# Rows of the maxima and one small result stored from ScalarE's queue, and two pieces of work moved by a unit

## The chip, the cores and the metric

The kernel runs on the 8 cores of one Trainium2 chip. Each core has five engines with an instruction stream each: TensorE (PE; its weight loads are shown as PEld), VectorE (DVE), ScalarE (ACT), GpSimd (POOL) and SyncE (SP). DMAs are issued by the stream of one of these engines and run beside it. The engines wait for each other by semaphores alone, which the program writes out by hand. The cores do not exchange data. The metric is the device time of the slowest core in microseconds.

## The reference

One layer of a streaming encoder runs for two groups: 2048 new frames (the prompt) and 32 frames of a running stream (the sample) with 2048 cached keys and values. The input is normalised, and one projection of it gives a short gated convolution (mixer A), queries, keys, values and forget logits for 8 heads of 64 (mixer B), and two gates for the merge:

```
y_A = B * causal_depthwise_conv3(C * x_A) * silu(z_A)
y_B = attention(q, k, v; logit[t,s] += sum_{s<j<=t} log f_j, s <= t) * silu(z_B)
y   = LayerNorm(ALPHA * h + W_out(sigmoid(g_A) * P_A(y_A) + sigmoid(g_B) * P_B(y_B)))
```

The outputs are y, k, v, the forget logs and the last convolution rows, for both groups. All of it is float32; the kernel splits each operand of a matmul into a high and a low part and adds three products (the function `three`, lines 668 to 670).

## The kernel before

**The work of a core.** Every core computes keys and values of all frames, but the queries, gates and outputs of an eighth of them: 256 prompt frames and 4 sample frames. The order is written out by hand in one block for each engine. First come keys and values in 8 chunks. Then the own projections follow in 34 tiles (q, mixer A, z_B) with the scores of the cached keys between them (`in_tile`, `cache_scores`). Then attention runs in 64 units, 8 for each head (unit u is head u // 8, group u % 8 of 256 keys). The merge gates and the cached values are spread over the units as filling (`PARTS_AT`). At the end come two more projections, the output tiles and the last normalisation.

**A unit on PE.** The loop calls `logits(u)` (lines 903, 904 and 906), then pieces of the maxima of a later head (`MAX_AT`, `max_piece`, line 849), then a part of a gate tile or of the cached values (lines 821 and 822), then `weigh(u - 2)`, the product of probabilities and values, and, where `NEG_AT` says so, `turn_neg` (line 856). ACT takes the exponentials of unit u twice (lines 1232 and 1235), and DVE makes their low part (`low_p`, line 1613), for which `weigh(u)` waits. `logits(u)` waits until the exponentials of unit u - 3 are done.

**The maxima.** The softmax subtracts a bound for each query block: the maximum over six pieces of keys (`MAX_CHUNKS`). PE computes a piece into one bank, and DVE reduces it (`read_max`, lines 1507 and 1510). `max_piece` waits until DVE has read the piece before, as there is one bank. On DVE the pieces of unit u stand ahead of `low_p(u)`, and the weight splits of that unit (`low_w`, line 1358) behind it. When all six are read, DVE forms the negative maximum as a high and a low row (`whole_max`, lines 1517 to 1523), PE turns it (`turn_neg`), ACT copies the 4 x 128 result to SBUF (`read_neg`, line 1171), and POOL sends two DMAs of 1 KB each into the last two rows of `q_main` of that head (`load_q_rows`, line 1822). `logits` of the head's first unit waits for them (`q_rows`). Head 0 is done ahead of the units and so are the first four pieces of head 1. Head 1's last two stand in units 0 and 1 and its turn in unit 2. For a head h from 2 on the turn stands in unit 8 * (h - 1) + 3.

**Weights.** SP loads each weight tile (line 509), ACT makes the high part (line 1075), DVE the low part. In the units a tile is split as soon as its slot is free (`SPLIT_AT`), on ACT behind the exponentials and behind `read_neg`.

**The end.** y of the prompt is turned into rows in two halves n of 128 frames. DVE applies the mean and the gain (line 1762), and the inverse deviation and the shift (line 1768), and SP stores 512 columns at a time (line 661). The 4 sample frames stay as columns: PE sums them for mean and variance (lines 1034 and 1049), ACT copies the sums (lines 1297 and 1299), POOL centres, squares, adds EPS (line 1934), raises to -1/2 (1936), multiplies by that (1938) and by the gain (1942), adds the shift (1944). PE turns the result (1052), ACT copies it (1301), and SP stores it (line 657) between the two halves of y of the prompt. SP then waits for the landing of the stores (line 664), and all engines meet.

Of the kernel before, what the change touches and what calls it, by code (L numbers as in the profile page):

```python
# [15 lines left out]
F32 = mybir.dt.float32  # L16
F32R = mybir.dt.float32r
BF16 = mybir.dt.bfloat16
ALU = mybir.AluOpType
ACT = mybir.ActivationFunctionType  # L20
# [3 lines left out]
P = 128  # L24
D = 1024
KT = D // P
# [4 lines left out]
H = 8  # L31
HD = 64
# [7 lines left out]
SOWN = DEC // CORES  # L40
# [8 lines left out]
EPS = 1e-5  # L49
# [31 lines left out]
NG = NB // 2  # L81
# [2 lines left out]
NM = len(MAX_CHUNKS)  # L84


MAX_AT = {0: [(1, 4)], 1: [(1, 5)]}
for _h in range(2, H):
    for _i in range(NM):
        MAX_AT[NG * (_h - 2) + 5 + _i] = [(_h, _i)]  # L90
NEG_AT = {2: 1} | {NG * (h - 1) + 3: h for h in range(2, H)}


def last_unit(m):
# [73 lines left out]
def build(nc, x, ln_in, w_tiles, w_f, b_f, conv_w, cache_logf, ln_out, ln_out_cols, keep, phantom, halo_keep,  # L168
# [10 lines left out]
    def sem(name):  # L179
        held.append(nc.alloc_semaphore(name=name))  # L180
        return held[-1]

    def sb(name, shape, at, dt=F32):
        size = 2 if dt == BF16 else 4
        for n in shape[1:]:
            size *= n
        assert base + at + size <= 224 * 1024, (name, base + at + size)
        return nc.alloc_sbuf_tensor_at(f"sb_{name}", list(shape), dt, offset=base + at)
# [12 lines left out]
    def keep_sb(name, shape, dt=F32):  # L201
        n = 2 if dt == BF16 else 4
        for w in shape[1:]:
            n *= w
        at = top[0]
        top[0] += (n + 31) // 32 * 32
        return sb(name, shape, at, dt)
# [30 lines left out]
    neg_rows = [keep_sb(f"neg_rows{i}", [4, P], F32R) for i in range(2)]  # L238
# [48 lines left out]
    def later(name, shape, dt=F32):  # L287
        nonlocal at
        n = 2 if dt == BF16 else 4
        for w in shape[1:]:  # L290
            n *= w
        out = sb(name, shape, at, dt)
        at += (n + 31) // 32 * 32
        return out
# [10 lines left out]
    qm = later("q_main", [HR, H, OWN], F32R)  # L305
# [33 lines left out]
    def temp(name, shape, dt=F32):  # L339
# [3 lines left out]
        for w in shape[1:]:  # L343
# [19 lines left out]
    ln_cols = sb("ln_out_columns", [P, 2, KT], ks_at + 4 * ATT + 12 * P)  # L363
# [20 lines left out]
    y_row = sb("y_sample_rows", [KT * SOWN, P], st_at + 4 * P)  # L384
    s_mean, s_var, s_rstd = (sb(f"sample_{n}", [P, SOWN], st_at + 8 * P + 32 * i)
                             for i, n in enumerate(("mean", "var", "rstd")))
    y_cols, y_cen, y_sq = (sb(f"sample_{n}", [P, KT, SOWN], st_at + 8 * P + 96 + 4 * KT * SOWN * i)
                           for i, n in enumerate(("y", "centred", "squares")))
# [15 lines left out]
    mean_bank, row_bank = bank[3], bank[4]  # L404
# [28 lines left out]
    km_ones, qm_ones = sem("km_ones"), sem("qm_ones")  # L433
    km_in, ks_in, v_in = [sem(f"km_in{i}") for i in range(3)], [sem(f"ks_in{i}") for i in range(2)], \
        [sem(f"v_in{i}") for i in range(2)]
    max_done, max_read, max_step, neg_turned, neg_read = (
        sem(s) for s in ("max_done", "max_read", "max_step", "neg_turned", "neg_read"))
    k_copied = sem("k_copied")
    q_rows = [sem(f"q_rows{i}") for i in range(2)]
# [5 lines left out]
    late_in, osm_done, fold_done, ysm_done, ybs_hi, ybs_lo = (  # L445
        sem(s) for s in ("late_in", "osm_done", "fold_done", "ysm_done", "ybs_hi", "ybs_lo"))
    m_step, mx_hi, mx_lo, y_part, y_done, y_turned = (
        sem(s) for s in ("m_step", "mx_hi", "mx_lo", "y_part", "y_done", "y_turned"))
    o_stats, o_aggr, o_var, o_rstd, o_gained, o_done, y_out = (
        sem(s) for s in ("o_stats", "o_aggr", "o_var", "o_rstd", "o_gained", "o_done", "y_out"))  # L450
# [3 lines left out]
    s_kept, s_moment, s_read, s_calc, s_turned, s_out = (  # L454
        sem(s) for s in ("s_kept", "s_moment", "s_read", "s_calc", "s_turned", "s_out"))
# [39 lines left out]
    def _(sp):  # L495
# [127 lines left out]
        for u in range(UNITS):  # L623
            h, g = divmod(u, NG)
# [27 lines left out]
        for m in range(N_IN + TAIL - 1, N_W - TAIL):  # L652
            load_w(W_KV + RAW_NEXT[m])
        for n in range(2):
            if n:
                sp.wait_ge(s_out, 1)
                sp.dma_start(y_sample, y_row[:, :]).then_inc(y_out, 16)
            for half in range(2):
                cols = slice(512 * half, 512 * half + 512)
                sp.wait_ge(o_done, 2 * n + half + 1)  # L660
                sp.dma_start(y_prompt[n * P:(n + 1) * P, cols], y_out_sb[n][:, cols]).then_inc(y_out, 16)
# [11 lines left out]
    def _(pe):  # L673
# [161 lines left out]
        def max_piece(h, i):  # L835

            u = NM * h + i
            a, c = MAX_CHUNKS[i]
            if i == 0:
                pe.wait_ge(km_in[h % 3], 32 * (h // 3 + 1))  # L840
            if u == 0:
                pe.wait_ge(q_moved, 96 * QT)
                pe.wait_ge(qm_ones, 1)
                pe.wait_ge(f_lo, 3)
            else:
                pe.wait_ge(max_read, u)
            if i == 0 and h:
                pe.wait_ge(neg_read, h)
            pe.matmul(max_bank[:, 0:SB], qm[0:HD + 2, h, a * P:(a + 1) * P], km[h % 3][0:HD + 2, c * SB:(c + 1) * SB],  # L849
                      start=True, stop=True).then_inc(max_done, 1)  # L850
# [73 lines left out]
        for u in range(UNITS + 2):  # L924
            h, g = divmod(u, NG)
            if u < UNITS:
                logits(u)
                for what in MAX_AT.get(u, []):
                    max_piece(*what)
# [5 lines left out]
            if u >= 2:  # L935
                weigh(u - 2)
            if u in NEG_AT:
                turn_neg(NEG_AT[u])

# [108 lines left out]
        for i in range(KT):  # L1048
            last = pe.matmul(mean_bank[:, 2 * SOWN:3 * SOWN], mean_w[:, :], y_sq[:, i, :], start=(i == 0), stop=(i == KT - 1))  # L1049
        last.then_inc(s_moment, 1)  # L1050
        pe.wait_ge(s_calc, 7)
        pe.transpose(row_bank[0:KT * SOWN, 0:P], y_cen[:, :, :].rearrange("p i t -> p (i t)"), eye[:, :]).then_inc(s_turned, 1)

    @block.scalar
    def _(act):
# [111 lines left out]
        def read_neg(h):  # L1167
            act.wait_ge(neg_turned, h + 1)
            if h >= 2:
                act.wait_ge(q_rows[h % 2], 32 * (h // 2))  # L1170
            act.activation(neg_rows[h % 2][:, :], neg_bank[0:4, 0:P], ACT.Copy).then_inc(neg_read, 1)

        def evict(m):
            kind, j = KINDS[m]
# [79 lines left out]
        for u in range(UNITS + 2):  # L1254
            h, g = divmod(u, NG)
# [4 lines left out]
            if h and g == (4 if h % 2 else 2):  # L1260
                copy_o(h - 1)
            if u in NEG_AT:
                read_neg(NEG_AT[u])
            for m in SPLIT_AT.get(u, []):
# [31 lines left out]
        act.wait_ge(s_moment, KT)  # L1296
        act.activation(s_mean[:, :], mean_bank[:, 0:SOWN], ACT.Copy).then_inc(s_read, 1)
        act.wait_ge(s_moment, KT + 1)
        act.activation(s_var[:, :], mean_bank[:, 2 * SOWN:3 * SOWN], ACT.Copy).then_inc(s_read, 1)
        act.wait_ge(s_turned, 1)  # L1300
        act.activation(y_row[:, :], row_bank[0:KT * SOWN, 0:P], ACT.Copy).then_inc(s_out, 1)

    @block.vector
    def _(dve):
# [332 lines left out]
        for u in range(UNITS + 2):  # L1637
            h, g = divmod(u, NG)
            for what in MAX_AT.get(u, []):
                read_max(*what)  # L1640
            if u < UNITS:
                low_p(u)
            for hh_, i in MAX_AT.get(u, []):
                if i + 1 == NM:
# [127 lines left out]
    def _(pool):  # L1772
# [43 lines left out]
                               ck_past_d[i].rearrange("(t h) q -> h t q", h=H)).then_inc(ck_s_in, 16)  # L1816
                pool.dma_start(rows[:, PAST:SKEYS], ck_new_d[i]).then_inc(ck_s_in, 16)

        def load_q_rows(h):
            pool.wait_ge(neg_read, h + 1)  # L1820
            for i in range(2):
                pool.dma_start(qm[HD + 2 + i:HD + 3 + i, h, :].bitcast(F32).rearrange("a (t q) -> a t q", q=P),
                             neg_rows[h % 2][2 * i:2 * i + 2, :].bitcast(F32)).then_inc(q_rows[h % 2], 16)

        def copy_k(h):
            pool.wait_ge(km_in[h % 3], 32 * (h // 3 + 1))
            if h >= 2:
# [3 lines left out]
        def store_sums(h):  # L1831

            pool.wait_ge(o_copied, h + 1)
            pool.dma_start(sums_d[h:h + 1, :], oh[h % 2][HD:HD + 1, :]).then_inc(sums_out[h % 2], 16)
            if h % 2:
                if h >= 5:
                    pool.wait_ge(yb_lo, h // 2 - 1)
                pool.dma_start(opair[h // 2 % 2][HD:P, :], oh[1][0:HD, :]).then_inc(osh_in, 16)
# [54 lines left out]
                pool.wait_ge(km_ones, i)  # L1893
            pool.memset(km[i][HD:HR, :].bitcast(F32), 1.0).then_inc(km_ones, 1)
        copy_k(0)
        load_q_rows(0)
        copy_k(1)
        load_q_rows(1)
        for h in range(H):
            if h + 2 < H:  # L1900
                copy_k(h + 2)
                if h % 2:
                    store_sums(h)
                load_q_rows(h + 2)
                if h % 2 == 0:
                    store_sums(h)
                spread_sums(h)

        pool.wait_ge(km_ones, 3)
# [20 lines left out]
        pool.tensor_tensor(y_sq[:, :, :], y_cen[:, :, :], y_cen[:, :, :], ALU.mult).then_inc(s_calc, 1)  # L1930
        pool.wait_ge(o_var, 1)
        pool.tensor_tensor(rstd3[:, :], var3[:, :], power[:, :].broadcast_to([P, 2]), ALU.pow).then_inc(o_rstd, 1)
        pool.wait_ge(s_read, 2)
        pool.tensor_scalar(s_var[:, :], s_var[:, :], EPS, None, ALU.add).then_inc(s_calc, 1)
        pool.wait_ge(s_calc, 3)
        pool.tensor_tensor(s_rstd[:, :], s_var[:, :], power[:, :].broadcast_to([P, SOWN]), ALU.pow).then_inc(s_calc, 1)
        pool.wait_ge(s_calc, 4)
        pool.tensor_tensor(y_cen[:, :, :], y_cen[:, :, :], per_token(s_rstd), ALU.mult).then_inc(s_calc, 1)
        pool.wait_ge(late_in, 32)
        gain_c, shift_c = (ln_cols[:, i, :].unsqueeze(2).broadcast_to([P, KT, SOWN]) for i in range(2))  # L1940
        pool.wait_ge(s_calc, 5)
        pool.tensor_tensor(y_cen[:, :, :], y_cen[:, :, :], gain_c, ALU.mult).then_inc(s_calc, 1)
        pool.wait_ge(s_calc, 6)
        pool.tensor_tensor(y_cen[:, :, :], y_cen[:, :, :], shift_c, ALU.add).then_inc(s_calc, 1)

    ctx.close()
# [104 lines left out]
```

## Time and profile before

The kernel takes 530.32 us (median of 3 runs, 529.46 to 532.17). The profiled execution took 534.42 us, with a span of 532.6 us on core 6, the slowest.

| engine | busy us | share | instructions |
|---|---|---|---|
| PE | 503.5 | 95% | 4043 |
| PEld | 482.6 | 91% | 4043 |
| DVE | 350.7 | 66% | 684 |
| ACT | 217.5 | 41% | 441 |
| POOL | 118.9 | 22% | 202 |

The spans of the eight cores lie between 521.4 and 532.6 us. A busy PE in the table is not PE at its peak, since matmuls are pipelined and their ends are modelled. The clock that the throttle granted to PE has two levels, 1.2 and 2.4 GHz, shown as 0.50 and 1.00. An idle time that ends at an instruction is shown behind it with what released it.

### The profile page before, as it was taken

To read this page: it belongs to the slowest core of one execution; us is meant where nothing else is said; L and a number is where in the kernel's file an instruction comes from. 1 tells how busy PE (TensorE), PEld (TensorE's weight loads), DVE (VectorE), ACT (ScalarE), POOL (GpSimd) and SP (SyncE) were. 2 spreads that over 40 slices of the span, in tenths; PEclk is the share of its full clock that TensorE was granted. 3 is DMA by queue.
4 is the path that set the end of the run, shared out by engine and by line. 5 is a ranking of instruction groups with operands and counts; after the bars stand their busy time and mean duration, and the time that the engine had idled before them with its cause. 6 is when DMAs were issued, how large, how long until landed. Compare 5 with 4: busy or idle time off the path is not lost. (4 is left out here: it accounts for less than half of the span.)

```text
span 532.6 us, 10287 instructions; the slowest of 8 cores (521.4 to 532.6 us)
## 1 busy us (share of the span) xinstructions
PE 503.5 (95%) x4043; PEld 482.6 (91%) x4043; DVE 350.7 (66%) x684; ACT 217.5 (41%) x441; POOL 118.9 (22%) x202
## 2 busy tenths in 40 slices
PE   6998999999999999989999998999999997999981
PEld 2998999999999999989998998999999975899981
DVE  5895656465665744147798876666886875879644
ACT  4632213133322233144555554556465564666200
POOL 1041322222221413057810200121133131000103
PEclk9999999999999999989999997999999997899995
DMA  7849595959687574999999976448866898456002
GB/s 222 299 65 155 158 101 156 151 175 189 135 133 123 104 99 77 161 230 261 249 303 256 339 214 162 126 133 237 223 181 188 241 195 265 156 205 198 1 2 80
DMA packets 51596, 92.53 MB, mean 174 GB/s; under 512 B 8174, under 2 KB 34246, under 8 KB 50524
## 3 DMA queue, kind: packets, MB, share of 16 engines
q1 hardware_dynamic: 49372, 89.28, 70.0%
q0 software_dynamic: 2176, 2.60, 2.2%
q8 instruction: 32, 0.52, 0.5%
q14 instruction: 16, 0.13, 0.1%
HBM read 70.34 MB, written 19.72 MB: 169 GB/s over the span
## 5 line engine op out<-in xcount | busy, mean ns | idle before, releaser
L668 PE MATMUL bank<-sb_own_h_hi,sb_w_hi 128*128 128x260 f32 (+1 forms) x320 | 94.7, 296 | 0.0
L1358 DVE TENSOR_TENSOR sb_w_lo<-sb_w_raw,sb_w_hi 128x1024 fp32r<-128x1024 f32 x64 | 78.1, 1221 | 23.9 <-ACT sb_w_hi L1075 23.8
L669 PE MATMUL bank<-sb_own_h_lo,sb_w_hi 128*128 128x260 f32 (+1 forms) x320 | 93.1, 291 | 0.0
L670 PE MATMUL bank<-sb_own_h_hi,sb_w_lo 128*128 128x260 f32 (+1 forms) x320 | 93.1, 291 | 0.0
L668 PE MATMUL bank<-sb_wv_hi,sb_h_hi 128*128 128x256 f32 (+3 forms) x272 | 79.6, 293 | 2.4 <-DVE sb_h_lo L1365 2.4
L670 PE MATMUL bank<-sb_wv_hi,sb_h_lo 128*128 128x256 f32 (+3 forms) x272 | 77.9, 286 | 0.0
L669 PE MATMUL bank<-sb_wv_lo,sb_h_hi 128*128 128x256 f32 (+3 forms) x272 | 77.6, 285 | 0.0
L1075 ACT ACTIVATE sb_w_hi<-sb_w_raw 128x1024 fp32r<-128x1024 f32 x64 | 67.8, 1059 | 21.2 <-PE bank L670 15.9
L668 PE MATMUL bank<-sb_h_hi,sb_wk_hi 128*128 128x256 f32 (+1 forms) x256 | 73.0, 285 | 1.8 <-DVE sb_h_lo L1365 1.8
L669 PE MATMUL bank<-sb_h_lo,sb_wk_hi 128*128 128x256 f32 (+1 forms) x256 | 73.7, 288 | 0.0
L670 PE MATMUL bank<-sb_h_hi,sb_wk_lo 128*128 128x256 f32 (+1 forms) x256 | 73.3, 286 | 0.0
L669 PEld LDWEIGHTS bank<-sb_own_h_lo,sb_w_hi 128*128 128x128 f32 x320 | 61.9, 193 | 1.8
L668 PEld LDWEIGHTS bank<-sb_own_h_hi,sb_w_hi 128*128 128x128 f32 x320 | 62.2, 194 | 0.4 <-DVE sb_w_lo L1358 0.2
L670 PEld LDWEIGHTS bank<-sb_own_h_hi,sb_w_lo 128*128 128x128 f32 x320 | 61.9, 193 | 0.0
L668 PEld LDWEIGHTS bank<-sb_wv_hi,sb_h_hi 128*128 128x128 f32 (+1 forms) x272 | 51.0, 188 | 3.2 <-DVE sb_h_lo L1365 2.8
L668 PEld LDWEIGHTS bank<-sb_h_hi,sb_wk_hi 128*128 128x128 f32 x256 | 49.4, 193 | 2.0 <-DVE sb_h_lo L1365 2.0
L669 PEld LDWEIGHTS bank<-sb_wv_lo,sb_h_hi 128*128 128x128 f32 (+1 forms) x272 | 51.1, 188 | 0.2
L670 PEld LDWEIGHTS bank<-sb_wv_hi,sb_h_lo 128*128 128x128 f32 (+1 forms) x272 | 51.0, 187 | 0.2
L1107 ACT ACTIVATE sb_v_own<-bank 32x256 f32<-32x256 f32 x34 | 12.8, 376 | 90.9 <-DMA d_values_lo<-sb_v_stage_lo 58.6
L669 PEld LDWEIGHTS bank<-sb_h_lo,sb_wk_hi 128*128 128x128 f32 x256 | 49.1, 192 | 0.0
L670 PEld LDWEIGHTS bank<-sb_h_hi,sb_wk_lo 128*128 128x128 f32 x256 | 48.8, 191 | 0.0
L1232 ACT ACTIVATE sb_probs_hi<-bank 128x512 fp32r<-128x512 f32 (+3 forms) x64 | 26.3, 411 | 50.9 <-PE bank L906 50.1
(268 smaller groups left out, 1181.3 us busy)
## 6 DMA issues: line engine op xcount, KB each, us to landing
sb_w_raw<-w_tiles SPq DMA_DIRECT2D x67, 512.0 KB, 8.3
sb_x<-x SPq DMA_DIRECT2D x16, 512.0 KB, 7.5
d_values_hi<-sb_v_stage_hi SPq DMA_DIRECT2D x8, 528.0 KB, 8.8
d_values_lo<-sb_v_stage_lo SPq DMA_DIRECT2D x8, 528.0 KB, 13.0
sb_values_hi<-d_values_hi SPq DMA_DIRECT2D x8, 528.0 KB, 7.4
sb_values_lo<-d_values_lo SPq DMA_DIRECT2D x8, 528.0 KB, 8.9
sb_k_main<-d_keys_hi SPq DMA_DIRECT2D x8, 512.0 KB
sb_k_cross<-d_keys_lo SPq DMA_DIRECT2D x8, 512.0 KB, 8.5
```

What stands on the lines that cost most here:

```text
L668: pe.matmul(out, w[0], x[0], start=first, stop=False)
L669: pe.matmul(out, w[0], x[1], start=False, stop=False)
L670: return pe.matmul(out, w[1], x[0], start=False, stop=last)
L1075: act.activation(to, of[:, :, :], ACT.Copy).then_inc(w_hi, 1)
L1107: act.activation(vown[t % 2][o, half * ATT // 2:(half + 1) * ATT // 2], of[o], ACT.Copy)
L1232: act.activation(high, logit, ACT.Exp).then_inc(p_hi, 1)
L1358: dve.tensor_tensor(lo, raw_of(n)[0][:, :, :], hi.bitcast(F32), ALU.subtract).then_inc(w_lo, 1)
```

## The change

Four edits. The two DMAs of the negative maxima are issued by ACT, right behind its copy of the rows, and POOL's `load_q_rows` goes (POOL's copies of keys and stores of sums then follow each other without a wait for ACT). The pieces (1, 4) and (1, 5) of head 1 move from units 0 and 1 to units 1 and 2, and its turn from unit 2 to unit 3. The store of `y_row` moves from SP to the end of ACT's stream. In the sample's normalisation EPS is added by ACT's copy of the variance, and the multiplication by the gain stands ahead of the wait for that copy.

```diff
-MAX_AT = {0: [(1, 4)], 1: [(1, 5)]}
+MAX_AT = {1: [(1, 4)], 2: [(1, 5)]}
...
-NEG_AT = {2: 1} | {NG * (h - 1) + 3: h for h in range(2, H)}
+NEG_AT = {3: 1} | {NG * (h - 1) + 3: h for h in range(2, H)}
@@ sync
         for n in range(2):
-            if n:
-                sp.wait_ge(s_out, 1)
-                sp.dma_start(y_sample, y_row[:, :]).then_inc(y_out, 16)
             for half in range(2):
@@ tensor, the last turn
-        pe.wait_ge(s_calc, 7)
+        pe.wait_ge(s_calc, 6)
@@ scalar, read_neg
             act.activation(neg_rows[h % 2][:, :], neg_bank[0:4, 0:P], ACT.Copy).then_inc(neg_read, 1)
+            if h == 0:
+                act.wait_ge(qm_ones, 1)
+            act.wait_ge(neg_read, h + 1)
+            for i in range(2):
+                act.dma_start(qm[HD + 2 + i:HD + 3 + i, h, :].bitcast(F32).rearrange("a (t q) -> a t q", q=P),
+                              neg_rows[h % 2][2 * i:2 * i + 2, :].bitcast(F32)).then_inc(q_rows[h % 2], 16)
@@ scalar, the end
-        act.activation(s_var[:, :], mean_bank[:, 2 * SOWN:3 * SOWN], ACT.Copy).then_inc(s_read, 1)
+        act.activation(s_var[:, :], mean_bank[:, 2 * SOWN:3 * SOWN], ACT.Copy, bias=EPS).then_inc(s_read, 1)
         act.wait_ge(s_turned, 1)
         act.activation(y_row[:, :], row_bank[0:KT * SOWN, 0:P], ACT.Copy).then_inc(s_out, 1)
+        act.wait_ge(s_out, 1)
+        act.dma_start(y_sample, y_row[:, :]).then_inc(y_out, 16)
@@ gpsimd
-        def load_q_rows(h):
-            pool.wait_ge(neg_read, h + 1)
-            for i in range(2):
-                pool.dma_start(qm[HD + 2 + i:HD + 3 + i, h, :].bitcast(F32).rearrange("a (t q) -> a t q", q=P),
-                             neg_rows[h % 2][2 * i:2 * i + 2, :].bitcast(F32)).then_inc(q_rows[h % 2], 16)
...
         copy_k(0)
-        load_q_rows(0)
         copy_k(1)
-        load_q_rows(1)
         for h in range(H):
             if h + 2 < H:
                 copy_k(h + 2)
-                if h % 2:
-                    store_sums(h)
-                load_q_rows(h + 2)
-                if h % 2 == 0:
-                    store_sums(h)
+                store_sums(h)
                 spread_sums(h)
...
         pool.tensor_tensor(rstd3[:, :], var3[:, :], power[:, :].broadcast_to([P, 2]), ALU.pow).then_inc(o_rstd, 1)
+        pool.wait_ge(late_in, 32)
+        gain_c, shift_c = (ln_cols[:, i, :].unsqueeze(2).broadcast_to([P, KT, SOWN]) for i in range(2))
+        pool.wait_ge(s_calc, 2)
+        pool.tensor_tensor(y_cen[:, :, :], y_cen[:, :, :], gain_c, ALU.mult).then_inc(s_calc, 1)
         pool.wait_ge(s_read, 2)
-        pool.tensor_scalar(s_var[:, :], s_var[:, :], EPS, None, ALU.add).then_inc(s_calc, 1)
-        pool.wait_ge(s_calc, 3)
         pool.tensor_tensor(s_rstd[:, :], s_var[:, :], power[:, :].broadcast_to([P, SOWN]), ALU.pow).then_inc(s_calc, 1)
         pool.wait_ge(s_calc, 4)
         pool.tensor_tensor(y_cen[:, :, :], y_cen[:, :, :], per_token(s_rstd), ALU.mult).then_inc(s_calc, 1)
-        pool.wait_ge(late_in, 32)
-        gain_c, shift_c = (ln_cols[:, i, :].unsqueeze(2).broadcast_to([P, KT, SOWN]) for i in range(2))
         pool.wait_ge(s_calc, 5)
-        pool.tensor_tensor(y_cen[:, :, :], y_cen[:, :, :], gain_c, ALU.mult).then_inc(s_calc, 1)
-        pool.wait_ge(s_calc, 6)
         pool.tensor_tensor(y_cen[:, :, :], y_cen[:, :, :], shift_c, ALU.add).then_inc(s_calc, 1)
```

## Rows read from the trace of the kernel before

**Rows 1.** The cores: span and mean granted clock of PE.

```profile
core 4: 528.8 us, clock 0.977
...
core 6: 532.6 us, clock 0.968
core 7: 532.2 us, clock 0.971
```

**Rows 2.** Timeline, core 6, 515 to 533: start us, us, engine, line, operation.

```profile
521.77 0.65 POOL L1934 TENSOR_SCALAR sb_sample_var<-sb_sample_var 128x4 f32<-128x4 f32 x1 [1.27 <-ACT sb_sample_var L1299]
...
522.50 1.05 POOL L1936 TENSOR_TENSOR sb_sample_rstd<-sb_sample_var,sb_small 128x4 f32<-128x4 f32 x1
523.57 1.40 DVE L1768 SCALAR_TENSOR_TENSOR sb_y<-sb_y,sb_small,sb_out_shift 128x512 f32<-128x512 f32 x2
...
524.55 0.52 POOL L1942 TENSOR_TENSOR sb_sample_centred<-sb_sample_centred,sb_ln_out_columns 128x32 f32<-128x32 f32 x1
525.15 0.24 POOL L1944 TENSOR_TENSOR sb_sample_centred<-sb_sample_centred,sb_ln_out_columns 128x32 f32<-128x32 f32 x1
...
526.17 0.33 SPq L657 DMA_DIRECT2D y_sample<-sb_y_sample_rows  x1
526.54 0.90 SPq L661 DMA_DIRECT2D y_prompt<-sb_y  x2
```

**Rows 3.** Waits of SP, core 6, 500 to 540: total us, times, longest.

```profile
SPq L664 <- DMA y_prompt<-sb_y: 1.9, 1, 1.9
```

**Rows 4.** Timeline, core 6, around the last head's rows.

```profile
437.08 0.27 ACT L1171 ACTIVATE sb_neg_rows<-bank 4x128 fp32r<-4x128 f32 x1 [0.40 <-PE bank L856]
...
437.64 1.03 POOL L1822 DMA_DIRECT2D sb_q_main<-sb_neg_rows  x2 [1.69 <-ACT sb_neg_rows L1171]
...
440.30 0.78 DVE L1613 TENSOR_TENSOR sb_probs_lo<-sb_probs,sb_probs_hi 128x192 fp32r<-128x192 f32 x2
...
441.87 0.21 PE L668 MATMUL bank<-sb_probs_hi,sb_values_hi 128*66 128x96 f32 x1
...
446.18 0.35 PE L903 MATMUL bank<-sb_q_main,sb_k_main 68*128 68x256 f32 x1 [3.81 <-DMA sb_q_main<-sb_neg_rows]
```

**Rows 5.** Line 1822 on core 7, 434 to 440: who waited, and landings.

```profile
  PE bank L903: 2.0, 1
...
DMA to landing us min/median/max: 5.7/5.8/5.9
```

**Rows 6.** Timeline, core 7, units 1 and 2.

```profile
322.44 0.37 PE L903 MATMUL bank<-sb_q_main,sb_k_main 68*128 68x224 f32 x1 [0.18 <-DVE sb_ya_b L1566]
...
324.61 0.50 PE L849 MATMUL bank<-sb_k_main,sb_q_main 66*128 66x512 f32 x1 [1.41 <-DVE sb_piece_max L1510]
...
326.04 1.23 DVE L1358 TENSOR_TENSOR sb_w_lo<-sb_w_raw,sb_w_hi 128x1024 fp32r<-128x1024 f32 x1 [0.26 <-ACT sb_w_hi L1075]
326.04 0.26 PE L903 MATMUL bank<-sb_q_main,sb_k_main 68*128 68x192 f32 x1
...
327.18 0.69 DVE L1510 CUSTOM_DVE_ANT_0 bank<-bank,sb_masks_b 128x512 f32<-128x512 f32 x1
...
328.93 0.27 PE L856 MATMUL bank<-sb_eye,sb_neg_max 128*4 128x128 f32 x1 [0.77 <-DVE sb_neg_max L1523]
```

**Rows 7.** Timeline, core 6, unit 12's low part and its use.

```profile
351.56 0.43 DVE L1613 TENSOR_TENSOR sb_probs_lo<-sb_probs,sb_probs_hi 128x256 fp32r<-128x256 f32 x1 [1.36 <-ACT sb_probs L1235]
...
356.12 0.22 PE L668 MATMUL bank<-sb_probs_hi,sb_values_hi 128*66 128x128 f32 x1
```

**Rows 8.** Line 1822 on core 6: landings of all sixteen.

```profile
DMA to landing us min/median/max: 1.6/4.8/7.8
```

**Rows 9.** Stretch of core 6: busy by engine, PEclk, DMA share, GB/s.

```profile
324.00:328.00 4.00, 3.85 (x17) 3.72 (x18) 3.21 (x8) 2.60 (x6) 0.00 (x0) 0.50 0.47 98
```

**Rows 10.** Stretches of core 7, the same columns.

```profile
444.00:448.00 4.00, 4.00 (x25) 3.49 (x24) 3.14 (x4) 2.50 (x5) 0.21 (x1) 0.50 0.65 195
448.00:452.00 4.00, 4.00 (x25) 3.40 (x25) 3.46 (x5) 2.86 (x6) 0.00 (x0) 0.69 0.39 131
```

## The prediction, made before the changed kernel ran

> **What bounds the kernel now.** I read the cores first, then PE's waits, then the timeline around each wait that the diff touches, and the last 15 us as a timeline. The slowest cores are 6 and 7, within 0.4 us of each other [rows 1], so a gain counts only where both have it. From about 324 us to the end of attention PE is the bound: ACT and DVE sit between its units with time to spare, and PE waits for others at few places. Three of them lie in the reach of this change.
>
> At the end, y_sample's store stands on SP's queue ahead of y_prompt's second half. The second half is computed by 524.97 (the two DVE instructions of L1768 start at 523.57 and take 1.40), but SP issues y_sample at 526.17 and the second half at 526.54 [rows 2]. SP then waits 1.9 us for the landing [rows 3], and the closing steps of SP follow.
>
> At the start of the last head, PE waits for that head's rows of maxima: 3.81 us on core 6 until 446.18 [rows 4], 2.0 us on core 7 [rows 5]. At the start of attention, unit 1 waits 1.41 us on core 7 until DVE has read the piece before (L849 at 324.61), and turn_neg(1) waits another 0.77 us (L856) [rows 6].
>
> **The tail.** Sums on core 6's own clock. The store of y_sample leaves SP, so SP issues the second half's two stores as each is ready, the last at about 525.05. Now the last one is issued at about 526.99 (two in 0.90 us from 526.54) and lands at 527.44 + 1.9 = 529.34, so 2.35 us after its issue [rows 2, 3]. After: 525.05 + 2.35 = 527.40, a gain of 1.95 us, in every core, since nothing of it depends on the core.
>
> The rival for the end is y_sample itself. Its chain on POOL loses two steps. The addition of EPS goes into ACT's copy: L1934 starts at 521.77, its follower L1936 at 522.50, so 0.73 us. The multiplication by the gain moves ahead of the wait for the variance: L1942 starts at 524.55, its follower L1944 at 525.15, so 0.60 us. POOL is idle for 1.27 us ahead of L1934, which covers the 0.52 us moved there; without that cover the 0.52 us would come back [rows 2]. The row is then ready 1.33 us earlier, and ACT issues at about 524.85 what SP issued at 526.17. If it takes the 2.35 us of the larger store it lands at 527.2, beside y_prompt. ACT does nothing else by then. I take 1.95; the low end is 1.5 (y_sample half a microsecond later on ACT's queue), the high end 2.0.
>
> **The rows of maxima on ACT's queue.** Per head it removes two issues from POOL (1.03 us for two) and adds two to ACT, behind a wait for ACT's own copy. POOL has idle time around them and gains nothing that anyone waits for. Copies of keys and stores of sums that stood behind the wait on POOL may go out earlier, and I price that at nothing. No issue from ACT is in the trace. The nearest rows are SP's 0.33 us (L657) and POOL's 0.52 us, so ACT is held for 0.66 to 1.03 us per head [rows 2, 4].
>
> Queued behind it are the next unit's exponentials, a gate's eviction and a weight split. In head 2 the low part of unit 12's probabilities is done at 351.99 and PE takes it at 356.12, a slack of 4.1 us [rows 7]. The tightest place is the last head: DVE ends two low parts at 441.08, the first at about 440.7, and PE takes that one at 441.87 [rows 4]. A hold of 1.03 us fits into 1.2 us. Price: 0, with 0.5 us as the upper end there.
>
> What can be won is the wait of the last head. ACT needs no hop to POOL (copy ends 437.35, POOL starts at 437.64), which is 0.3 us. The landing is open: POOL's sixteen took 1.6, 4.8 and 7.8 us (least, median, most) [rows 8]. Core 6's last took 7.8, core 7's 5.9 [rows 4, 5]. The bounds are no change at all and the whole wait. I take the median of 4.8 for ACT: core 6 gets 3.0 + 0.3 = 3.3 of its 3.8 us, core 7 gets 1.1 + 0.3 = 1.4 of its 2.0.
>
> The page DMA: Bandwidth & Descriptors of the Trainium skill (Specifications) puts the first byte of a hardware-issued DMA about 0.4 us before a software-issued one; no row of this trace shows it. With that alone core 7 would get an estimated 0.7 us in place of 1.4, and the sum would be smaller by 0.7.
>
> **Head 1's pieces a unit later.** This removes the 1.41 us wait in unit 1, and a larger one comes due. The order on core 7 [rows 6]: logits(1) runs 322.44 to 323.20. A piece and a part of the gate tile take 1.43 us (324.61 to 326.04). From 326.04 to 328.16 (0.77 before L856) PE does logits(2), a part, and the first weighing, 2.12 us.
>
> In the new order PE does logits(1), piece (1,4), which finds its bank free, the part, and logits(2) of some 0.6 us: 323.20 + 1.43 + 0.6 = 325.2. Now piece (1,5) needs DVE to have read (1,4). Before, DVE read it while it waited for the first exponentials. In the new order that read belongs to unit 1, behind unit 0's low part and the weight split L1358 (326.04 to 327.27). It stands where L1510 of piece (1,5) stands now, at 327.18, and ends near 327.95. PE waits 2.75 us, then does piece (1,5) of 0.33 us and the remaining 1.52 us. It is at 329.8 where it was at 328.93 (turn_neg's own wait is gone): 0.9 us later. The rows of head 1 leave a unit later too, about 2 us, and are needed at unit 8, some 8 us after.
>
> PE's clock makes this worse or not. After the same 1.4 us wait, core 6 ran at 0.50 granted (1.2 GHz of 2.4) from 324 to 328 [rows 9]; core 7 did not fall. The longer wait should bring core 7 down as well. Four microseconds at half cost 2.0, and a part of the stretch now passes while PE waits, so I take 1.0 for core 7 and nothing new for core 6. The bounds are 0 and 3.25 (core 7's own stretch behind the last head's wait: 4.0 us at 0.50 and 2.5 us' worth in the slice at 0.69, 6.5 us at half) [rows 10]. So 1.9 on core 7, 0.9 on core 6.
>
> The Trainium skill's TensorE: Matmul & The Clock Gate (Why this matters for your kernels) warns of idle gaps between bursts of matmuls as what puts the clock back to half. Core 6's row agrees with it, core 7's pace does not. [...]
>
> **Sum.** Core 7: 532.2 - 1.95 - 1.4 + 1.9 = 530.75. Core 6: 532.6 - 1.95 - 3.3 + 0.9 = 528.25. The slowest core goes from 532.6 to 530.75, so -1.85 us. The profiled execution took 534.42 us (span 532.6 and 1.8 around it); the median of the runs is 530.32, and I carry the difference over unscaled: 528.5 us, 0.35% faster. Half a percent, 2.65 us, is about what a measurement can tell from no change (527.67 to 532.97).
>
> **Rivals.** (1) The last head's wait goes whole and the half-clock stretch behind it too. Core 7: 1.95 + 1.95 + 3.25 - 1.9 = 5.25 off. Then core 4 (528.8) sets the end at 528.8 - 1.95 + 1.9 = 528.75, so -3.85: 526.5 us. For it: landings of 1.6 us exist [rows 1, 5, 8, 10]. Against it: transfers are dense there, and DVE's low part of unit 55 is late as well.
>
> (2) The rows land no sooner, since it is the crowd of transfers that makes them slow, not the queue. Core 7: -1.95 - 0.3 + 1.9; core 6: -1.95 - 0.3 + 0.9. The slowest is 531.85, so -0.75: 529.6 us. For it: POOL's landings differ by five times with the same issue [rows 8]. The Trainium skill's DMA: Bandwidth & Descriptors (SWDGE vs HWDGE vs iDMA) says that all issuing engines' DMAs run on the same 16 engines and interleave. That is this rival.
>
> (3) The wait for piece (1,4) puts core 7 at half for the full 6.5 us: 0.9 + 3.25 in place of 1.9, so 533.0 against 532.6: 530.7 us. For it: core 7's stretch has that length after a 2.0 us wait [rows 5, 10]. Against it: core 7 did not fall here before.
>
> (4) Slower: ACT is held by an issue for as long as the transfer takes, 4.8 us. It decides from 1.2 us of hold in the last head and from 4.1 us in the others. Then the last head waits 3.6 us and five more 0.7 each, 7.1 us, against 1.85 won: +5.2, 535.5 us. For it: no issue of ACT's is in the trace. Against it: SP issues y_prompt's stores 0.5 us apart while the transfers take 2.35 [rows 2, 3].
>
> That the kernel doesn't do what the diff says has no opening: all of these stores have one issuer.
>
> **Chances.** Forecast 0.42 (own range 527.2 to 530.2); (1) 0.34, (2) 0.12, (3) 0.06, (4) 0.06. The range 525.4 to 532.0 reaches through (1) to (3) and leaves (4) and the far end of (1) out. Faster by over 0.5%: (1) and 0.04 of the forecast, 0.38. Slower: (4), and 0.04 from (3) and (2), 0.10. Within: 0.52.
>
> **What would show it.** SP issues y_prompt's second half right behind the DVE instructions of L1768, not some 2 us later, and no longer waits for ACT's row. PE's wait for the last head's rows at 0.5 us or less on cores 6 and 7. A new PE wait of about 2.75 us ahead of L849 in unit 2, DVE as its releaser, with PEclk at 0.5 behind it on most cores. ACT's issues under 0.6 us each, and no PE wait for L1613 in units 12 to 52. The prediction is wrong if the piece waits no longer than 1.4 us, if the last head's wait is unchanged, or if y_sample lands last.

## The result, and the profile of the changed kernel

The changed kernel takes 536.36 us (median, 534.73 to 537.76) against 530.32: 1.0100 of before, 95% interval 1.0069 to 1.0131. It is slower by 1%, where 528.5 and 0.35% faster were predicted, and lies outside the range of 525.4 to 532.0. Timed again beside the experiments it stands at 1.0057 (1.0035 to 1.0079), so it is slower both times, by half a percent to one.

The cores first (span, mean granted clock; the same view as [rows 1]):

```profile
core 0: 525.3 us, clock 0.985
core 1: 536.0 us, clock 0.970
...
core 4: 531.5 us, clock 0.976
...
core 6: 529.8 us, clock 0.982
core 7: 530.9 us, clock 0.973
```

Cores 6 and 7, for which the sum was made, did get shorter, by 2.8 and 1.3 us. Core 1 went from 526.4 to 536.0. Which core is the slowest differs between executions, so from here on I read means over the eight cores of a profiled execution: 526.8 us before, 530.7 after.

Two stretches carry the difference. From ACT's copy of head 0's rows to its copy of head 7's (L1171 before, L1168 after) the mean grows from 132.75 to 138.54 us, 5.8 more. From there to the end it falls from 94.4 to 92.8.

PE's waits on core 1 from 300 to 460 us (releaser: total us, times, longest):

```profile
PE bank L846 <- DVE sb_piece_max L1515: 6.0, 6, 2.9
PE bank L665 <- DVE sb_probs_lo L1618: 1.2, 1, 1.2
PE bank L900 <- DMA sb_q_main<-sb_neg_rows: 1.2, 1, 1.2
```

Before, the same view of core 1 has `PE bank L849 <- DVE sb_piece_max L1510: 2.0, 2, 1.4`. L846 is `max_piece`, L849 of before. The wait of 2.9 is the one that was forecast for unit 2. Of the other five (0.5 to 0.9 each), one was there before. The timeline of the longest of them, in unit 14:

```profile
352.21 0.27 ACT L1168 ACTIVATE sb_neg_rows<-bank 4x128 fp32r<-4x128 f32 x1 [0.75 <-PE bank L853]
352.51 1.17 ACTq L1173 DMA_DIRECT2D sb_q_main<-sb_neg_rows  x2
353.78 0.38 ACT L1235 ACTIVATE sb_probs_hi<-bank 128x256 fp32r<-128x256 f32 x1 [1.30 <-issue]
...
354.85 1.07 ACT L1072 ACTIVATE sb_w_hi<-sb_w_raw 128x1024 fp32r<-128x1024 f32 x1
...
355.95 1.23 DVE L1363 TENSOR_TENSOR sb_w_lo<-sb_w_raw,sb_w_hi 128x1024 fp32r<-128x1024 f32 x1 [1.06 <-ACT sb_w_hi L1072]
...
357.10 0.69 DVE L1515 CUSTOM_DVE_ANT_0 bank<-bank,sb_masks_b 128x512 f32<-128x512 f32 x1
...
357.90 0.50 PE L846 MATMUL bank<-sb_k_main,sb_q_main 66*128 66x512 f32 x1 [0.88 <-DVE sb_piece_max L1515]
```

ACT issues two DMAs in 1.17 us and stands still for 1.30 ("issue": it waits for nothing else). The exponentials, the weight split, DVE's low part of the weights and DVE's reading of the piece follow each other, each behind the last, and PE's next piece waits for that reading. The same place before, on the same core:

```profile
343.67 0.27 ACT L1171 ACTIVATE sb_neg_rows<-bank 4x128 fp32r<-4x128 f32 x1 [0.75 <-PE bank L856]
344.11 0.38 ACT L1232 ACTIVATE sb_probs_hi<-bank 128x256 fp32r<-128x256 f32 x1 [0.18 <-PE bank L906]
...
348.04 0.14 DVE L1510 DVE_READ_ACCUMULATOR2_ANT sb_piece_max<- 128x1 f32 x1
...
348.32 0.48 PE L849 MATMUL bank<-sb_k_main,sb_q_main 66*128 66x512 f32 x1
```

DVE is done at 348.18 and PE begins at 348.32: 0.14 us to spare, with no wait on show. From ACT's copy to this piece it was 4.65 us and is 5.69.

The end, counted from the start of the small DVE instruction that stands ahead of both halves (L1757 before, L1762 after) to the end of the span (the closing stretch from here on): 13.23 us before, 10.93 after, means over the eight cores. The closing step of each engine (DRAIN: ns min/median/max, start us), core 0, before and then after:

```profile
L1946 DVEq DRAIN  x1: 1326/1326/1326, 518.7 to 518.7; - x1
L1946 POOLq DRAIN  x1: 5850/5850/5850, 520.1 to 520.1; - x1
...
L1946 SPq DRAIN  x1: 13/13/13, 524.6 to 524.6; - x1
```

```profile
L1937 POOLq DRAIN  x1: 5105/5105/5105, 518.5 to 518.5; - x1
...
L1937 SPq DRAIN  x1: 13/13/13, 522.5 to 522.5; - x1
```

Before, SP is through at 524.6 and POOL at 526.0; after, 522.5 and 523.6. The engines meet behind POOL both times, not behind SP's landing.

### The profile page after: what moved, and what is told of

It is laid out like the page before. It is cut to its first block and busy times, and to the rows that moved or that the text cites. A ratio compares the mean times of both kernels' runs of the same rounds, so it can differ in the third digit from the quotient of the medians.

```text
span 536.0 us, 10287 instructions; the slowest of 8 cores (525.3 to 536.0 us)
## 1 busy us (share of the span) xinstructions
PE 504.5 (94%) x4043; PEld 481.4 (90%) x4043; DVE 349.2 (65%) x684; ACT 217.1 (41%) x441; POOL 109.8 (20%) x185
## 5 line engine op out<-in xcount | busy, mean ns | idle before, releaser
L1363 DVE TENSOR_TENSOR sb_w_lo<-sb_w_raw,sb_w_hi 128x1024 fp32r<-128x1024 f32 x64 | 79.7, 1246 | 28.2 <-ACT sb_w_hi L1072 27.9
L1618 DVE TENSOR_TENSOR sb_probs_lo<-sb_probs,sb_probs_hi 128x512 fp32r<-128x512 f32 (+3 forms) x64 | 35.8, 561 | 18.2 <-ACT sb_probs L1238 17.7
```

Of the source, the lines that this page charges most:

```text
L1363: dve.tensor_tensor(lo, raw_of(n)[0][:, :, :], hi.bitcast(F32), ALU.subtract).then_inc(w_lo, 1)
L1618: dve.tensor_tensor(pl[u % 3][:, 0:w], p32[u % 2][:, 0:w], ph[u % 3][:, 0:w].bitcast(F32), ALU.subtract)\
```

## The experiments

**Each part alone.** Three kernels take one part of the change each, and a fourth all but the moved pieces.

```diff
 rows on ACT + the end, pieces back in place
-MAX_AT = {1: [(1, 4)], 2: [(1, 5)]}
-NEG_AT = {3: 1} | ...
+MAX_AT = {0: [(1, 4)], 1: [(1, 5)]}
+NEG_AT = {2: 1} | ...
```

The end alone:

> The kernel before with the two edits of the end alone (the store of y_row from ACT, EPS in ACT's copy and the gain ahead of the variance); rows from POOL and head 1's pieces in units 0 and 1 as before. My theory: the end was read rightly, 1.95 us go, so 528.4 us, 0.996 of before. Rival: y_sample itself lands last from ACT's queue and takes the gain back, 530.3 us. In the trace: SP issues y_prompt's second half right behind the DVE instructions of L1768.

Pieces alone:

> The kernel before with head 1's pieces in units 1 and 2 and its turn in unit 3 alone; rows from POOL, the end as before. Theory 1 (both causes): PE's wait for piece (1,5) in unit 2 is 2.9 us as in the changed kernel, and PE runs at half its clock behind it on all cores: 0.9 us and up to 3.25 us more, so 533 us (1.005). Rival 2 (the held ACT is all of the loss): the piece wait only takes the place of the two waits before it, 531 us (1.001). Rival 3 (the pieces are all of the loss): 6 us and more, 538 us (1.015).

Rows on ACT alone:

> The kernel before with the rows of the maxima issued by ACT alone; pieces and the end as before. Theory 1 (both causes): each head's issue holds ACT 1.3 us, the exponentials, the low parts and the reading of the second piece of the next-but-one unit come late by as much, and PE waits 0.5 to 0.9 us at L849 in units 6, 14, 22, 30, 38 and perhaps 46, 3.2 us in all, less some 0.7 us won in the last head: 532.8 us (1.005). Rival 2 (the held ACT is all of the loss): 538 us (1.015). Rival 3 (the pieces are all of the loss): 529.6 us (0.999).

All but the pieces:

> The changed kernel with head 1's pieces back in units 0 and 1 and its turn in unit 2; the rows from ACT's queue and the edits of the end stay. Theory 1 (both causes): 1.95 us less than the kernel with the rows alone, 530.9 us (1.001). Rival 2 (the held ACT is all of the loss): 536 us (1.011). Rival 3 (the pieces are all of the loss): 527.7 us (0.995).

| kernel | time of before (95%) | head 0's copy to head 7's, us | closing stretch, us |
|---|---|---|---|
| before | 1 | 132.75 | 13.23 |
| the end alone | 0.9978 (0.9944 to 1.0012) | 132.59 | 12.25 |
| pieces alone | 1.0057 (1.0030 to 1.0084) | 135.09 | 13.23 |
| rows on ACT alone | 1.0011 (0.9974 to 1.0048) | 134.96 | 11.93 |
| all but the pieces | 1.0031 (1.0001 to 1.0062) | 135.12 | 11.05 |
| all (first profile, both timings) | 1.0100, 1.0057 | 138.54 | 10.93 |

(The two columns on the right are means over eight cores of the profiled execution.) Neither loss is alone. The moved pieces cost 2.3 us of attention and the rows on ACT 2.2; both rivals that give everything to one of them fall. The rows on ACT alone are no slower in the timing than can be told from no change, since 1.3 us come back in the closing stretch, which I had not expected of that kernel. The end alone gave 0.98 us in the trace, half of what I expected; its timing cannot be told from no change. All but the pieces was expected at 1.001 and came out at 1.0031; its closing stretch is 0.9 us shorter than with the rows on ACT alone, but the timing does not show that gain.

The pieces' 2.3 us, in the kernel with the pieces alone, on core 7 (stretches of 4 us: busy by engine, PEclk, DMA share, GB/s):

```profile
322.00:326.00 4.00, 2.51 (x10) 2.41 (x11) 3.49 (x10) 1.14 (x3) 0.00 (x0) 0.61 0.63 145
326.00:330.00 4.00, 4.00 (x23) 3.98 (x22) 0.49 (x1) 1.05 (x3) 0.00 (x0) 0.53 0.88 257
330.00:334.00 4.00, 4.00 (x39) 3.94 (x38) 2.10 (x3) 2.30 (x6) 1.00 (x2) 1.00 0.08 29
```

Around the wait of 2.9 us and behind it the clock is at its lower level: PE does 10 matmuls in the stretch that holds the end of the wait and 23 in the next, instead of 39. Adding up (1 - PEclk) over all stretches of attention gives a mean of 2.56 us lost with the pieces moved, 1.07 before, so by this estimate 1.5 of the 2.3 us are the clock and the rest the wait. Core 3 bears it out: PE waits the same 2.9 us there, but PEclk stays at 1.00, and from copy to copy it needs 132.9 us where the other seven need 134.5 to 135.7. So the expected fall "on all cores" came on seven.

The parts do not quite add up to the whole in attention: 2.2 + 2.3 = 4.5 against 5.8 (5.1 in the second profile). One reason shows in the waits: with both, PE also waits at the piece of unit 6 (0.52 us at 339.15 on core 1), since head 1's rows are now issued in unit 3, close ahead of the pieces of units 5 and 6. With the rows alone they go in unit 2, and unit 6 has no wait. What is left of the difference, 0.8 us in the first profile and next to nothing in the second, is not explained.

**Does the length of ACT's issue make the waits?**

```diff
-            for i in range(2):
-                act.dma_start(qm[HD + 2 + i:HD + 3 + i, h, :]..., neg_rows[h % 2][2 * i:2 * i + 2, :]...)
+            for i in range(4):
+                act.dma_start(qm[HD + 2 + i // 2:HD + 3 + i // 2, h, P * (i % 2):P * (i % 2) + P]..., neg_rows[h % 2][i:i + 1, :]...)
```

> The kernel before with the rows issued by ACT, as four DMAs per head instead of two; pieces and end as before. Theory (ACT stands still for the issue): 0.57 us per DMA, 2.4 to 2.6 us per head instead of 1.3. From the first copy of rows to the last one is 132.7 us before and 135.0 with two DMAs per head; with four it should be 140 (a further 1.0 to 1.2 us in each of five heads at least), and PE's waits at L849 go from 4.0 us to 9 or so. Rival (the waits come with ACT's wait for its own copy or with the transfer, not with the length of the issue): 135 us, and 4.0 us of waits.

Core 2, PE's waits at the pieces, ACT's issue in unit 11 and PE's wait in unit 14:

```profile
PE bank L849 <- DVE sb_piece_max L1517: 9.8, 9, 2.6
```

```profile
346.89 2.43 ACTq L1177 DMA_DIRECT2D sb_q_main<-sb_neg_rows  x4
...
353.53 0.50 PE L849 MATMUL bank<-sb_k_main,sb_q_main 66*128 66x512 f32 x1 [2.13 <-DVE sb_piece_max L1517]
```

The issue takes twice as long, and the wait of 0.88 becomes 2.13, 1.25 more for 1.26 more of issue. That is the theory. The transfers are not the cause: when POOL sends the same sixteen extra DMAs (a kernel of the next experiment), the waits at the pieces are 1.9 us in the mean, as before, and from copy to copy it is 133.8 us. The total was sized too low: 145 to 149 us from copy to copy on six cores where I expected 140, since new waits appear in more units and the clock falls behind them (5 to 9 us lost on these cores; cores 0 and 6 run about a third of attention at half and need 167 and 163). The one run of this kernel took 562.3 us, 532.4 before.

**What closes the program?** One kernel moves only the store of y_row to ACT. Another gives POOL 16 more DMAs, by the same edit as above on POOL's `load_q_rows`.

> The kernel before with one edit: y_row is stored by ACT instead of SP. POOL's chain is as before, PE's last turn comes no sooner. Counted from the start of DVE's L1757 to the end of the span (before: 13.1 to 13.2 us on seven cores). Theory of the prediction (SP's last landing closes the program): y_prompt's second half is issued 2 us sooner, y_sample is then the last to land, some 0.9 us sooner, so 12.2 to 12.3. Rival (the closing step of POOL, which begins behind its last addition and takes 5.85 us, is what the others wait for): 13.1 to 13.2 as before.

> The kernel before with the rows of a head sent by POOL as four DMAs of half a KB instead of two of 1 KB, 16 more DMAs of POOL in all; nothing else is changed. Theory (POOL's closing step grows by 1.31 us / 16 = 0.08 us with each DMA that POOL has issued): POOL's step goes from 5.85 to 7.2 us, and from DVE's L1757 to the end is 14.5 us instead of 13.2. Rival (that step was shorter in the kernel with ACT's rows for another reason, such as fewer waits or a shorter last stretch of POOL): 5.85 and 13.2.

With the store moved the closing stretch is 13.1 to 13.2 us on four cores; on the other four POOL's chain ends 0.85 us later and so does the stretch, 13.9 to 14.0, as on core 1 before. Nothing is won, although SP issues y_prompt's second half 2.1 us sooner. SP's waits on core 0 there:

```profile
SPq L1945 <- PEq L1945: 3.3, 1, 3.3
SPq L661 <- DMA y_sample<-sb_y_sample_rows: 2.3, 1, 2.3
```

SP waits longer for the meeting, 3.3 us instead of 1.6. The view names PE's queue as what ended the wait, but PE's own closing step took 0.45 us and was over at 517.8; POOL's lasted until 522.8. With 16 more DMAs, core 0:

```profile
L1946 POOLq DRAIN  x1: 7155/7155/7155, 524.7 to 524.7; - x1
```

5.85 becomes 7.15 us, 0.082 for each DMA, and the closing stretch is 14.4 to 14.5 us on six cores. Both came out as the theory of POOL's closing step has it.

**A kernel that takes the gains alone.** The end's edits stay, the pieces stay where they were before, and the rows leave POOL but not onto ACT: SP issues them.

```diff
+        def load_q_rows(h):          # sync
+            sp.wait_ge(neg_read, h + 1)
+            ... two sp.dma_start, as POOL had them
...
+            if u in NEG_AT:          # one variant: "and NEG_AT[u] < H - 1", ACT issues head 7's
+                load_q_rows(NEG_AT[u])
             for m in SPLIT_AT[u]:
                 if m in RAW_NEXT:
                     load_w(W_KV + RAW_NEXT[m])
```

> The changed kernel, unaltered, beside the others. If the parts only add up (piece move 1.0057, rows on ACT 1.0011, the end 0.9978), it stands at 1.005 of before; if they make each other worse (a longer wait in unit 2 and the held ACT both bring the clock down), at 1.010 as it was measured first.

> Rows of all heads issued by SP, right ahead of the weight loads of the unit; the two edits of the end stay; pieces in units 0 and 1 as before. Theory (hold of ACT and piece move are the losses, POOL's closing step and its chain the gains): no PE wait at L849 beyond the two of before (2.0 us), POOL's closing step 1.3 us shorter, its chain 0.98 shorter: 2.3 us less, 0.9957. Rival (SP's rows land behind the 512 KB loads of its queue): the last head waits 3 us or more longer than before's 1 to 2 and the gain is gone, 1.001.

> As the kernel with SP's rows, but the last head's rows are issued by ACT. Theory: the held ACT costs nothing in the last head, since no pieces follow there; the last head's wait is 1 us or a little over as in the other kernels with ACT's rows: 0.995. Rival: if the last head's exponentials are late (as on one core of the changed kernel, 1.8 us), no better than with SP's rows.

The changed kernel again: 1.0057. SP's rows for all heads: 0.9970 (0.9944 to 0.9996). SP's rows with ACT's for the last head: 0.9953 (0.9923 to 0.9984), 530.76 us where before takes 533.42 on that chip, so it beats both kernels; against the end alone (0.9978) the intervals overlap. From copy to copy both need 132.4 to 132.7 us, as before, and the waits at the pieces are those of before; the closing stretch is 10.8 to 11.1. The expected sizes lie within the intervals. With SP's rows for all heads the last head waits 1.3 to 2.3 us on seven cores, much as before, not the 3 us more of the rival. What SP's wait for the rows holds back is only its next weight load, which could not go sooner, as its slot is freed by a split that stands behind the same copy: in heads 1 to 6 the first weight load behind the copy starts as long after it as before, to 0.01 us (cores 0 and 3).

**More DMAs off POOL.** POOL's 24 moves of q go to SP as well, in two spacings.

```diff
+            if 8 <= m < 8 + QT:      # second spacing: 8 + H, one head (three DMAs) each
+                move_q(m - 8)
```

> As the kernel with ACT's rows in the last head alone and SP's in the others, with POOL's 24 moves of q issued by SP too. Theory (0.082 us of POOL's closing step for each DMA that POOL has issued): the step is 1.96 us shorter again, but SP's own last landing stands 1.2 us ahead of POOL's end, so 1.2 us come off the end: 0.9925. Rival (the closing step is long for another reason, or SP's queue is late with the weights of the tiles ahead of attention): 0.995 or more.

> As the kernel with the 24 moves of q on SP, but three of them behind each of eight weight loads instead of six behind each of four. In that kernel SP issued them back to back from 250 to 269 us, 0.60 us each, the weight loads between them went out late, and attention began some 3 us later. Theory (it was the crowd on SP's queue that cost 3 us): three moves and a load are 2.4 us of issue, less than the 3.3 us that a tile takes, the loads stay early, and the shorter closing step is left: 1.2 us below the kernel with ACT's rows in the last head alone, 0.993. Rival (the moves cost SP's queue the same wherever they stand): 0.999.

0.9992 (0.9973 to 1.0011) and 1.0010 (0.9987 to 1.0033): no gain over before is left, where the kernel without these moves stood at 0.9953. The end did what was expected, in the first of them on core 0:

```profile
L1946 POOLq DRAIN  x1: 3148/3148/3148, 522.0 to 522.0; - x1
...
L1946 SPq DRAIN  x1: 13/13/13, 525.9 to 525.9; - x1
```

5.11 - 3.15 = 1.96 us, 24 times 0.082, and SP's landing now comes last (closing stretch 9.75). But head 0's rows are copied at 303.3 and 304.2 us instead of 299.6: SP issues moves and loads without a gap from 250 to 271 us, 0.60 us each, and PE waits for weights there (2 times, 3.3 us on core 0, `DVE sb_w_lo`; 1.0 us before). My second spacing rested on a tile taking 3.3 us while 2.4 us of issue go with it. It fell too: the loads went out at the even pace of 2.4 us, and PE waits 3.0 us. Whether another place earlier on SP's queue would do was not tried.

## Why the prediction was wrong, point by point

**The price of ACT's hold, 0, is the step that failed.** Its two terms were both off. The issue was bounded by 0.66 to 1.03 us per head; it takes 1.17 to 1.19 in six of the eight heads and stops ACT for 1.30. And the cover was measured at the wrong consumer: the low part of unit 12's probabilities with its 4.1 us [rows 7] is not the tightest that hangs on ACT. The piece of unit 14 is, by way of split, low weights and `read_max`, with 0.14 us. The prediction itself said that split and eviction stand behind the issue, and did not follow the split to DVE's queue. So 0 became 2.0 us with the rows alone (waits at L849 of 4.0 against 2.0, means over the eight cores) and 2.5 with the pieces moved.

**Rival (4) had the mechanism** (ACT held, the heads late) with a hold of 4.8 us and a deciding point of 4.1; a quarter of that hold was enough. Its 535.5 us is the nearest of all the numbers, for the wrong reason.

**The pieces** came out by their own steps: a wait of 2.9 us where 2.75 was worked out, released by `read_max` behind the weight split, with 0.8 us for the wait and 1.5 for the clock where 0.9 and 1.0 were taken. In the changed kernel's first profile every core loses 1.7 to 3.4 us to the clock in attention; before, four did. The third rival had that. The Trainium skill's TensorE: Matmul & The Clock Gate (Why this matters for your kernels) warns of idle gaps between bursts of matmuls as what puts the clock back to half. The traces agree in part: with the same wait of 2.9 us core 3 of the kernel with the pieces alone, and cores 0 and 7 of the changed kernel's second profile, lose nothing.

**The end: right size, wrong cause.** 1.95 us were to come from SP; 2.3 came, and none of it from there, so the size is luck. SP's 1.9 us for the landing [rows 3] were real, but SP then waited 1.6 us more for the meeting, a row of the same view that I passed over as fixed "closing steps". In the changed kernel it is y_sample that lands last (SP's last wait for a landing, 1.9 us on core 0, ends with it), which the prediction had named as a sign of being wrong; it lands ahead of POOL's end and costs nothing. POOL's chain came 0.98 us sooner where I worked out 1.33 (its raising to -1/2 took 1.45 us in place of 1.05), and POOL's closing step fell by 1.31 (5.85 to 4.54 us on core 0 with the rows on ACT alone) because of the rows, whose removal from POOL I had priced at nothing:

```profile
L1941 POOLq DRAIN  x1: 4542/4542/4542, 527.3 to 527.3; - x1
```

**The last head** got less than taken: core 6's wait went from 3.81 to 1.1 us, core 7's from 2.0 to 1.6, and the mean over eight cores from 1.8 to 1.3, in which core 3 waits 1.8 us for ACT's exponentials instead of the rows. Even that is not a sooner landing. From the end of ACT's copy to PE's start on the last head it is 6.8 us in the mean before and 6.6 after, and 6.4 with the rows on ACT alone; with POOL's rows it is 6.4 with the pieces alone and 6.5 with the end alone. The 8.8 us of core 6 before, on which the gain was worked out, was the longest of that execution. From issue to landing, the median of a core with four DMAs of half a KB per head is 2.5 to 4.6 us when ACT issues them and 4.1 to 5.1 when POOL does, so ACT's may land somewhat sooner in other heads; the longest are 6.9 to 8.3 against 7.1 to 9.3. This is rival (2) as far as the last head goes, and what the Trainium skill's DMA: Bandwidth & Descriptors (SWDGE vs HWDGE vs iDMA) says of issuers that share the same engines; the 6.4 to 6.8 us from either issuer agree.

**Summing on two cores of one execution** made the conditions of these two (core 7's clock, core 6's late landing) part of the forecast, and left out what every core pays. A mean over the eight cores would have been the steadier base.

## What to carry to other kernels

A small DMA that ACT issues cost ACT about 0.57 us here, in order with its other work. When you move one to a compute engine, follow everything queued behind it through the next engine's queue to the consumer with the least slack, and look for that slack as the gap between the releaser's end and the consumer's start, since a view of waits does not show a wait of zero. At the end of a program see which engine reaches the meeting last before working on any landing, and count the DMAs that POOL has issued in the whole program. SP, whose next load is ordered behind the same event anyway, took 16 such DMAs for nothing; with 24 more ahead of attention its weight loads were late.

## What the runs showed of the hardware

POOL's closing step grew by 0.082 us for each DMA that POOL issued, whether in attention (the rows) or ahead of it (the moves of q). With POOL's chain as before it takes 4.54 us with 16 DMAs fewer, 5.85 as it was, and 7.15 with 16 more; with the new chain, whose last addition is longer, 6.42 us as many as before, 5.11 with 16 fewer and 3.15 with 40 fewer (all core 0). POOL issues 67 DMAs in the kernel before; 67 times 0.082 are 5.5 us, by this estimate nearly the whole of the 5.85. The Trainium skill's VectorE: DVE Perf Modes (The DRAIN you can't avoid) puts the DRAINs of a kernel's preamble and postamble at some 12 ns on all five engines. In the closing step here, which carries a line of the kernel, SP's 13 ns are of that size; POOL's 5.85 us are not, and the measurement decides.

One DMA of rows (1 KB) is 0.57 us of ACT's stream (the first of a pair up to 1.4 in the first and last head), 0.56 to 0.64 of SP's in most heads and 0.50 to 0.53 of POOL's.

POOL's small instructions change length with their place: the same multiplication by the deviation took 0.78 us before and 0.24 after, the same addition of the shift 0.24 and 0.81. These two long ones begin 0.06 and 0.03 us behind the start of a DVE instruction of 0.74 us (core 0). That DVE is the cause was not tested.
